# Feed-forward: turn one's first weights loaded earlier, its products reordered, two feature buffers

**Profile.** One profiled execution on the slowest core, in us unless ns is written; L12 is line 12 of the kernel. 1 busy time (PEld: TensorE's weight loads), 2 busy tenths in 40 slices (PEclk: granted clock), 3 DMA queues, 4 the chain that ended last, 5 costly groups with the idle time before them and its releaser, 6 DMA issues. The chain is left out here.

```text
span 2902.7 us, 38699 instructions
## 1 busy us (share of the span) xinstructions
PE 2706.1 (93%) x14472; PEld 2232.2 (77%) x14473; DVE 1938.7 (67%) x2435; ACT 1352.6 (47%) x1911; POOL 578.0 (20%) x487
## 2 busy tenths in 40 slices
PE   8999988988997969999999699999999899999998
PEld 7988777777786758888888588766677688888887
DVE  4441158677764579999999663586768888887314
ACT  5111155455543257777777452336654334333312
POOL 0000035555450010000000340130000333341000
PEclk9999989899998979999999799999999899999999
DMA  6456211011006459999999631001031222223314
GB/s 202 178 190 250 76 54 62 36 37 36 27 9 222 176 203 408 409 410 409 410 415 370 206 106 50 22 1 60 1 110 44 73 87 87 76 83 110 140 48 160
DMA packets 165245, 439.31 MB, mean 151 GB/s; under 512 B 21836, under 2 KB 101760, under 8 KB 151808
## 3 DMA queue, kind: packets, MB, share of 16 engines
q1 hardware_dynamic: 150512, 383.60, 35.8%
q0 software_dynamic: 8848, 33.03, 3.0%
q10 hardware_dynamic: 5760, 20.97, 1.8%
HBM read 358.40 MB, written 79.17 MB: 151 GB/s over the span
## 5 line engine op out<-in xcount | busy, mean ns | idle before, releaser
L134 PE MATMUL psum<-part,expert_x_high 128*128 128x512 f32 x520 | 207.5, 399 | 2.9 <-issue 1.5
L136 PE MATMUL psum<-part,expert_x_low 128*128 128x512 f32 x520 | 203.7, 392 | 0.0
L134 PE MATMUL psum<-project_w_high,high 128*128 128x448 f32 (+1 forms) x512 | 194.7, 380 | 3.3 <-DVE low L398 3.3
L135 PE MATMUL psum<-project_w_low,high 128*128 128x448 f32 (+1 forms) x512 | 193.8, 379 | 0.0
L136 PE MATMUL psum<-project_w_high,low 128*128 128x448 f32 (+1 forms) x512 | 193.7, 378 | 0.0
L129 DVE TENSOR_TENSOR expert_down_low<-expert_down,expert_down_high 128x2048 fp32r<-128x2048 f32 x62 | 139.3, 2287 | 39.6 <-ACT expert_down_high L124 39.6
L971 POOL TENSOR_TENSOR mix_ab_step<-mix_abrb,mix_pair_mask 128x512 f32<-128x512 f32 x80 | 116.0, 1473 | 185.5 <-ACT mix_abrb L1106 185.1
L134 PE MATMUL psum<-part,ffn_w_high 128*128 128x512 f32 x352 | 140.2, 398 | 11.8 <-DVE ffn_w_low L129 6.9
L129 DVE TENSOR_TENSOR expert_gate_low<-expert_gate,part 128x2048 fp32r<-128x2048 f32 x64 | 143.8, 2287 | 9.9 <-ACT part L124 8.4
L129 DVE TENSOR_TENSOR expert_up_low<-expert_up,part 128x2048 fp32r<-128x2048 f32 x64 | 143.8, 2288 | 1.0 <-ACT part L124 1.0
L135 PE MATMUL psum<-ffn_b_low,ffn_w_high 128*128 128x512 f32 x352 | 139.0, 395 | 0.0
(11 more groups left out here) (707 smaller groups left out, 7589.1 us busy)
## 6 DMA issues: line engine op xcount, KB each, us to landing
expert_gate<-in_w_gate_dram SPq DMA_DIRECT2D x32, 2048.0 KB
expert_up<-in_w_up_dram SPq DMA_DIRECT2D x32, 2048.0 KB, 9.8
expert_down<-in_w_down_dram SPq DMA_DIRECT2D x32, 2048.0 KB, 10.8
ffn_w<-in_ffn_w_up_dram SPq DMA_DIRECT2D x44, 512.0 KB, 4.6
y_rows<-expert_y ACTq DMA_DIRECT2D x32, 512.0 KB, 10.9
hidden_rows<-ffn_hidden SPq DMA_DIRECT2D x20, 512.0 KB, 2.8
ffn_hidden<-hidden_rows SPq DMA_DIRECT2D x20, 512.0 KB, 4.0
down_w<-in_ffn_w_down_dram SPq DMA_DIRECT2D x39, 256.0 KB, 2.6
```

The source lines that it names most:

```text
L134: pe.matmul(out, left[0], right[0], start=start, stop=False)
L135: pe.matmul(out, left[0], right[1], start=False, stop=False)
L136: return pe.matmul(out, left[1], right[0], start=False, stop=stop)
```

**Timings so far.**

- time, median of 3 runs: 2897.43 us (2893.33 to 2905.24)
- profiled execution: 2904.49 us, span 2902.7 us
- PE busy: 2706.1 us (93%)
- DVE busy: 1938.7 us (67%)
- ACT busy: 1352.6 us (47%)
- granted TensorE clock, mean of the profiled execution: 0.965

**Reference program.**

```
h = rms_norm_2(x, norm_ffn_pre[l])
u = causal_dwconv(h @ ffn_w_up[l], ffn_conv_w[l]) + ffn_conv_b[l]
gate, up = jnp.split(u, 2, axis=-1)
x = x + rms_norm_2((jax.nn.silu(gate) * up) @ ffn_w_down[l], norm_ffn_post[l])
```

**Change tried.** SyncE loads turn one's first half of the c = 0 weights as soon as turn zero's second product is made, and loads the same block a second time into free memory (`a1_again`, in `acc[1]`); the second half follows after turn zero's fourth product. ScalarE and VectorE split the first half at once, and the sums are made from the second copy, since the split overwrites the first. TensorE begins turn one with `first` and `second`, which need only the first half, in banks 0 and 1, and puts `sixth` into bank 0 after ScalarE has copied it out. The c = 1 features of all turns but the last go into a second buffer, `u_late` (the memory of `x`), and `convolve(j, 1)` moves from the head of `gate_turn(j + 1)` to the end of `up_turn(j)`. In turn one, VectorE and ScalarE get an order of their own. The order of SyncE's loads and stores after turn one's first weights is as before.

```diff
     EARLY_TILES, LATE_TILES = slice(BANK, S - P), slice(S - P, S)
+    u_late = u_first[1]
+    copy_beside = junk[:, 0:BANK]
+    a1_again = acc[1][:, 0, :].rearrange("p (k n) -> p k n", k=KT)
     late_raw = junk[:, 0:BANK].rearrange("p (k n) -> p k n", k=HALF)
...
             [st.sem(f"{n}{c}") for c in range(2)] for n in ("first_copied", "combined", "scaled", "tapped"))
+        a1_again_loaded = st.sem("a1_again_loaded")
         silu_ready, hidden_ready, hidden_stored = st.sem("silu_ready"), st.sem("hidden_ready"), st.sem("hidden_stored")
...
                     load_x(t + X_ROWS)
-            load_after(0, 0)
+            sp.wait_ge(made1[0], 2)
+            load_half(2 * P, 0, 0, first_loaded)
+            sp.dma_start(a1_again, a["ffn_w_up_2"][:, 2 * P:3 * P].rearrange("(k p) n -> p k n", p=P)).then_inc(a1_again_loaded, 16)
+            sp.wait_ge(made4[0], 2)
+            load_half(2 * P, 0, 1, second_loaded)
             with sp.Fori(0, TURNS - 2) as j:
...
 
-            with pe.Fori(1, TURNS) as j:
+            pe.wait_ge(combined[0], COMBINED)
+            first(1, 0)
+            multiply(0, 1, "a12", "b21", made1)
+            pe.wait_ge(first_copied[0], 2)
+            pe.wait_ge(w_low_ready[0], SPLITS + 2)
+            multiply(0, 0, "s2", "t2", made2)
+            fifth(1, 0)
+            pe.wait_ge(w_low_ready[0], SPLITS + 3)
+            seventh(1, 0)
+            third(1, 0)
+            fourth(1, 0)
+            whole(1, 1)
+            with pe.Fori(2, TURNS) as j:
                 for c in range(2):
...
 
-            def scale_second(j, c):
+            def scale_second(j, c, u=u):
                 act.wait_ge(combined[c], j * COMBINED + COMBINED - 1)
-                scale(j, c, 1)
-            def scale_first(j, c):
+                scale(j, c, 1, u)
+            def scale_first(j, c, u=u):
                 act.wait_ge(combined[c], j * COMBINED + COMBINED)
-                scale(j, c, 0)
+                scale(j, c, 0, u)
 
...
             split_high(act, room.t_high[:, 2, :, :], room.t_raw[:, 2, :, :]).then_inc(t4_high, 1)
+            act.wait_ge(first_loaded[0], 32)
+            split_high(act, room.w_high[0][:, 0:2, :, :].rearrange("p a k n -> p (a k) n"), room.w[0][:, :, 0:P]).then_inc(w_high_ready[0], 1)
             act.wait_ge(combined[0], COMBINED)
...
                 scale(0, 0, m)
-            split_weights(1, 0)
+            act.wait_ge(summed[0], 2 * SUMS)
+            split_sums(0)
+            act.wait_ge(t2_ready, 2)
+            copy_first(1, 0, copy_beside)
+            split_a2(0)
             act.wait_ge(combined[1], COMBINED)
...
                 scale(0, 1, m, u_first[1])
-            def gate_turn(j, once=False):
-                act.wait_ge(tapped[0 if once else 1], j * TAPPED)
+            split_weights(1, 1)
+            gate(0)
+            act.wait_ge(tapped[1], TAPPED)
+            copy_first(1, 1, u_late[:, 0, 0:BANK])
+            split_weights(2, 0)
+            act.wait_ge(hidden_ready, 2)
+            scale_second(1, 0)
+            scale_first(1, 0)
+            gate(1)
+            act.wait_ge(hidden_stored, 32)
+            scale_second(1, 1, u_late)
+            scale_first(1, 1, u_late)
+            def gate_turn(j):
+                act.wait_ge(tapped[0], j * TAPPED)
                 copy_first(j, 0, in_u)
-                if once:
-                    gate(0)
                 split_weights(j, 1)
...
             def up_turn(j, last):
-                act.wait_ge(tapped[0], j * TAPPED + TAPPED)
-                copy_first(j, 1, in_u)
+                if last:
+                    act.wait_ge(tapped[0], j * TAPPED + TAPPED)
+                    copy_first(j, 1, in_u)
+                else:
+                    act.wait_ge(tapped[1], j * TAPPED)
+                    copy_first(j, 1, u_late[:, 0, 0:BANK])
                 if last:
...
                 act.wait_ge(hidden_stored, j * 32)
-                scale_second(j, 1)
-                scale_first(j, 1)
-            gate_turn(1, True)
-            up_turn(1, False)
+                scale_second(j, 1, u if last else u_late)
+                scale_first(j, 1, u if last else u_late)
             with act.Fori(2, TURNS - 1) as j:
...
 
-            def sums(j, c):
-                a1, a2, s = room.w[c][:, :, 0:P], room.w[c][:, :, P:2 * P], room.sums[c]
+            def sums(j, c, a1=None):
+                a1, a2, s = a1 or room.w[c][:, :, 0:P], room.w[c][:, :, P:2 * P], room.sums[c]
                 a11, a12, a21, a22 = a1[:, 0:HALF, :], a1[:, HALF:KT, :], a2[:, 0:HALF, :], a2[:, HALF:KT, :]
...
                 v.wait_ge(w_high_ready[c], j * SPLITS + 2)
+                low_a2_now(c)
+            def low_a2_now(c):
                 split_low(v, room.w_low[c][:, :, P:2 * P], room.w[c][:, :, P:2 * P],
...
                 v.wait_ge(w_high_ready[c], j * SPLITS + 3)
+                low_sums_now(c)
+            def low_sums_now(c):
                 split_low(v, room.sums_low[c][:].rearrange("p a k n -> p (a k n)"), room.sums[c][:].rearrange("p a k n -> p (a k n)"),
...
 
-            def u2(j, c, copied):
+            def u2(j, c, copied, b=1):
 
...
                 v.wait_ge(made2[c], j + 1)
-                v.tensor_tensor(mid[:], copied, bank[4 * c + 1][:], ALU.add).then_inc(combined[c], 1)
-            def u4(j, c):
+                v.tensor_tensor(mid[:], copied, bank[4 * c + b][:], ALU.add).then_inc(combined[c], 1)
+            def u4(j, c, u=u):
 
...
 
-            def c22_u3(j, c):
+            def c22_u3(j, c, u=u):
 
...
 
-            def c12(j, c):
+            def c12(j, c, u=u):
                 v.wait_ge(made3[c], j * 2 + 2)
...
 
-            def c21(j, c):
+            def c21(j, c, u=u):
                 v.wait_ge(made4[c], j * 2 + 2)
...
 
-            def c11(j, c, copied):
+            def c11(j, c, copied, u=u, b=0):
                 v.wait_ge(made1[c], j * 2 + 2)
-                v.tensor_tensor(in_u, copied, bank[4 * c][:], ALU.add).then_inc(combined[c], 1)
+                v.tensor_tensor(u[:, 0, 0:BANK], copied, bank[4 * c + b][:], ALU.add).then_inc(combined[c], 1)
 
...
             add_fourth(0)
-            sums(1, 0)
+            low_a1(1, 0)
+            v.wait_ge(a1_again_loaded, 16)
+            sums(1, 0, a1_again)
             add_sixth(1)
-            low_a1(1, 0)
+            v.wait_ge(w_high_ready[0], SPLITS + 2)
+            low_sums_now(0)
             add_second(1)
-            low_a2(1, 0)
-            low_sums(1, 0)
             add_fourth(1)
+            v.wait_ge(w_high_ready[0], SPLITS + 3)
+            low_a2_now(0)
             v.wait_ge(taps_ready, 1)
+            u2(1, 0, copy_beside, 0)
             convolve(0, 0, 1)
             convolve(0, 0, 0)
-            u2(1, 0, in_u)
+            v.wait_ge(tapped[0], TAPPED)
             u4(1, 0)
             c22_u3(1, 0)
-            convolve(0, 1, 1, u_first[1])
-            convolve(0, 1, 0, u_first[1])
-            def gate_turn(j, once=False):
-                if not once:
-                    convolve(j - 1, 1, 1)
-                    convolve(j - 1, 1, 0)
-                    u2(j, 0, in_u)
-                    u4(j, 0)
-                    c22_u3(j, 0)
+            low_a1(1, 1)
+            low_a2(1, 1)
+            low_sums(1, 1)
+            convolve(0, 1, 1, u_late)
+            convolve(0, 1, 0, u_late)
+            c12(1, 0)
+            c21(1, 0)
+            c11(1, 0, copy_beside, b=1)
+            in_late = u_late[:, 0, 0:BANK]
+            v.wait_ge(combined[0], 2 * COMBINED - 1)
+            u2(1, 1, in_late)
+            u4(1, 1, u_late)
+            c22_u3(1, 1, u_late)
+            hide(0)
+            low_a1(2, 0)
+            low_a2(2, 0)
+            low_sums(2, 0)
+            c12(1, 1, u_late)
+            c21(1, 1, u_late)
+            c11(1, 1, in_late, u_late)
+            convolve(1, 0, 1)
+            convolve(1, 0, 0)
+            convolve(1, 1, 1, u_late)
+            convolve(1, 1, 0, u_late)
+            def gate_turn(j):
+                u2(j, 0, in_u)
+                u4(j, 0)
+                c22_u3(j, 0)
                 low_a1(j, 1)
...
                 convolve(j, 0, 0)
-                u2(j, 1, in_u)
-                u4(j, 1)
-                c22_u3(j, 1)
+                u_now = u if last else u_late
+                u2(j, 1, u_now[:, 0, 0:BANK])
+                u4(j, 1, u_now)
+                c22_u3(j, 1, u_now)
                 if last:
...
                     low_sums(j + 1, 0)
-                c12(j, 1)
-                c21(j, 1)
-                c11(j, 1, in_u)
-            gate_turn(1, True)
-            up_turn(1, False)
+                c12(j, 1, u_now)
+                c21(j, 1, u_now)
+                c11(j, 1, u_now[:, 0, 0:BANK], u_now)
+                convolve(j, 1, 1, u_now)
+                convolve(j, 1, 0, u_now)
             with v.Fori(2, TURNS - 1) as j:
...
             up_turn(TURNS - 1, True)
-            convolve(TURNS - 1, 1, 1)
```

(1 more changed line is left out.)

**Outcome.** Run time stayed within half a per cent, up by 0.28%.

| | before | after |
|---|---|---|
| time, median of 15 runs | 2902.37 us (2893.33 to 2908.09) | 2906.60 us (2899.16 to 2916.50) |
| ratio of after to before, 95% interval | | 1.0028 (1.0017 to 1.0038) |
| profiled execution, its span | 2904.49 us, 2902.7 us | 2903.67 us, 2901.9 us |
| PE busy | 2706.1 us (93%) | 2699.2 us (93%) |
| granted TensorE clock, mean of the profiled execution | 0.965 | 0.966 |

What follows compares the result with a forecast made beforehand. The prediction took TensorE to bound the kernel where the change acts; 5 us lost at turn two's first addition, plus up to 2.9 us of slow clock, gave about 6 us more: 2903 us, range 2889 to 2913 us.

Steps and rivals of the forecast that it cites:

- turn one would begin at 2254.4 us: TensorE's start of turn one: 2254.4 us instead of 2261.3 us, without the 6.9 us wait for the new weights.
- 2 us of small waits: TensorE inside turn one: 2 us of small waits, its fourteen products ending near 2294 us.
- the hidden product of turn zero would end near 2289.5 us: VectorE in turn one: hidden product behind the seventh product of the second feature, near 2285.8 us, ending near 2289.5 us.
- the low split would follow 13.3 us later: Turn two's weights: low part begins 13.3 us after the hidden product ends, as before the change.
- TensorE would begin turn two near 2304 us: TensorE ahead of turn two: starts near 2304 us after a split of 1.2 us, having stood about 10 us.
- turn two's first addition would land near 2325.5 us: VectorE, behind turn one's additions and both convolutions: addition near 2325.5 us; its product before began about 2320.6 us; 5 us lost.
- the slow clock behind the idle might add up to 2.9 us: TensorE after the idle at turn two: slow clock may add up to 2.9 us.
- The other way that the prediction named: Turn two's weights early enough, VectorE catches up, all waits close: near 2882 us; chance 0.07 of over 0.5% faster.

**Why the prediction was right.**

The prediction was 2903 us, some 6 us more than before; the change made the kernel 0.28% slower. The main cause: it let TensorE begin turn one 7 us earlier, but turn two's weights were still requested only after turn zero's hidden rows were stored, and that request came 3.6 us later than before, 42.0 us in place of 38.4 us after a mark common to both traces (VectorE's last addition to turn zero's c = 0 features). So TensorE then stood 9.0 us ahead of turn two. With that one request moved ahead of the store, and nothing else, the kernel took 0.9986 of the time before in place of 1.0028, and the 9.0 us wait was gone. TensorE stood another 7.4 us inside turn two, for an addition that VectorE's list has behind both convolutions of turn one. The request is not all of that: with it moved, 7.8 us were left there, and only moving a convolution ahead of the low split of turn two's weights closed this wait.

Point by point, with the times after the change shifted by the 6.40 us by which its trace reached the stage earlier:

- That turn one would begin at 2254.4 us in place of 2261.3 us: its first matmul started at 2254.2 us, with no wait ahead of it. Right.
- That turn one would hold 2 us of small waits: it held 2.8 us in one place, where a product waits for an addition that queues behind turn zero's convolution. Its products, forecast to end near 2294 us, ended at 2296.0 us.
- That the hidden product of turn zero would end near 2289.5 us: 2291.4 us. That the low split would follow 13.3 us later, near 2302.8 us: 12.3 us later, at 2303.7 us. That TensorE would begin turn two near 2304 us after standing 10 us: 2305.0 us after 9.0 us. Right to 2 us in each term.
- That VectorE would still owe turn one's additions and both convolutions, so that turn two's first addition would land near 2325.5 us: the first into the feature buffer, for which the product waits, began at 2325.6 us, against 2320.0 us before, 5.6 us later; 5 us had been forecast.
- That the slow clock behind the idle might add up to 2.9 us: to the store of turn two's hidden rows the loss had grown to 8.0 us, 2.4 us more than at that addition. TensorE's matmuls started 0.43 us apart behind the second wait (granted clock 0.50 in the first 4 us), against 0.23 us a few microseconds on: the lower of the clock's two levels, 1.2 GHz, in place of 2.4 GHz. This stretch lay behind 7.4 us in which TensorE stood still.
- One term was missing from the sum. The loop was taken as unchanged, but with two feature buffers it runs faster: 266.3 us in place of 268.6 us between the stores of turns two and nine, 2.2 us won in seven turns, about 0.3 us a turn. Before, that addition of a turn stood behind the c = 1 convolution of the turn ahead and landed about when TensorE needed it: in turns three, five, six, seven and nine the first two matmuls behind it started 0.39 to 0.70 us and 0.34 us apart in place of 0.23 us, some 1.9 us in all. After, a single start 0.34 us behind the one ahead of it is left, in turn nine. This was read from the traces; that the second buffer is what did it was not run alone, so that is argued, not shown.

The sum by the traces, 8.0 lost and 2.2 won, is 5.8 us; 6 us had been forecast, and the ratio of the runs says 8.1 us (4.9 to 11.0). That the sum comes so near to 6 us is in part luck: the forecast had the addition 5 us later and about 1 us for the slow clock, the traces have 5.6 us and 2.4 us, and the 2.2 us won in the loop, which it did not have, take back about that surplus. All ratios, those of the experiments too, lie 0.0008 to 0.0016 above what the same comparison of traces gives; the intervals cover it, save in the run with the convolution moved, where the traces give 0.9994 and the interval begins at 0.9995. This was not followed up.

The other way that the prediction named, that turn two's weights come early enough, VectorE catches up, all waits close and the time is near 2882 us, failed at the order of the lists. Putting the hidden product back to where it stood before the change, so that store and request came 7.7 us earlier, brought the time to 1.0002 of before and the first wait to 1.3 us. Moving instead the convolution ahead of the low split closed the second wait and brought 1.0010, less of a gain than forecast, because GpSimd's sums of the same weights ran slower beside the convolution (8.6 us in place of 5.6 us). With all three moves the kernel took 0.9975 of the time before (median 2890.81 us, not 2882 us, with waits of 2.7, 1.4 and 2.6 us left): the early start was worth something, and the change as made spent it in turn two. That rules out the doubled load and the second buffer as the cause of the loss, since both were in that kernel; a smaller cost of theirs is not excluded. What the early weights alone are worth without the second buffer was not tried.

**What to carry to other kernels.**

When a stage is made to start earlier, follow what its next stage waits for back to the instruction that requests it: if that request hangs on work that does not move forward with it (here it even came 3.6 us later), the idle time moves one stage on, and here the slow clock moved with it: 22 matmuls in the 8 us behind the 9.0 us wait, where 36 fit at clock 1.00. In lists that run in order, a split or an addition that waits for a late transfer also holds up ready work behind it; look for idle time of an engine that others wait for (12.28 us here) and ask which ready work stood behind it. Before filling such a gap, ask what else runs in it: the work put there may slow the transfer's own chain.

**What the runs showed of the hardware.**

GpSimd's 128x512 float32 additions took 1.26 us each while VectorE stood still and 2.03 to 2.24 us beside VectorE's convolution; the four instructions of that convolution in turn took 7.88 us beside them and 5.10 us without. Both engines read two operands from SBUF there. The Trainium skill, page "SBUF — State Buffer", section "Who interferes with whom", says that a VectorE instruction with two SBUF inputs contends with a GpSimd instruction that reads SBUF, and that the port pair the two share is an exclusive lock. The longer times on both sides agree with the contention. Of the lock they show less: the convolution and the four additions together took 9.0 us (2297.46 to 2306.45 us), where one after the other they would have taken 10.1 us (5.10 + 4 x 1.26), so they overlapped in part, as far as GpSimd's spans, which the profile gives only roughly, can show. No run here separates waiting from sharing.

Not every wait of TensorE was followed by a slow stretch. Behind the 9.0 us and the 7.4 us, and behind the 2.6 us in the kernel with all three moves, the granted clock of the first matmuls was 0.50, the level of 1.2 GHz; behind the 2.8 us inside turn one it was 1.00, that of 2.4 GHz.
